# Writing out the expert loop of TensorE's program in a two-layer decoder trunk

## The diff under test

TensorE's program of the first pass has all eight experts written out. Its second pass, and all passes of the other engines, keep the loop.

```diff
@@ -2201,9 +2201,13 @@
                     index(q, 0)
                     turn_in(NE * q)
                 expert(q, 0)
-                with pe.Fori(1, NE - 1) as e:
-                    expert(q, e)
-                expert(q, NE - 1)
+                if q == 0:
+                    for e in range(1, NE):
+                        expert(q, e)
+                else:
+                    with pe.Fori(1, NE - 1) as e:
+                        expert(q, e)
+                    expert(q, NE - 1)
                 down(q, NE - 1, 1, last=True)
```

## The program it belongs to

```python
def swiglu(h, w1, w3, w2):
    a = jax.nn.silu(jnp.einsum('bsd,df->bsf', h, w1)) * jnp.einsum('bsd,df->bsf', h, w3)
    return jnp.einsum('bsf,fd->bsd', a, w2)

def moe_swiglu(h, w_router, w1, w3, w2):
    logits = jnp.einsum('bsd,de->bse', h, w_router).astype(jnp.float32)
    top_val, top_idx = lax.top_k(logits, TOP_K)
    top_gate = jax.nn.softmax(top_val, axis=-1)
    gates = jnp.sum(jax.nn.one_hot(top_idx, N_EXPERTS, dtype=jnp.float32)
                    * top_gate[..., None], axis=-2).astype(h.dtype)
    y = jnp.zeros_like(h)
    for e in range(N_EXPERTS):
        y = y + gates[..., e:e + 1] * swiglu(h, w1[e], w3[e], w2[e])
    return y
```

## The kernel as it stood

| | before |
|---|---|
| median of 3 runs | 1440.62 us (1439.87 to 1440.96) |
| the profiled execution: its time | 1439.34 us |
| the profiled execution: its span | 1437.5 us |
| TensorE matmuls busy | 1384.7 us, 96% of the span |
| TensorE weight loads busy (beside matmuls) | 791.6 us, 55% |
| VectorE, ScalarE, GpSimd busy | 394.7, 295.8, 20.5 us |
| mean granted TensorE clock | 0.982 |
| DMA | 438.65 MB, mean 305 GB/s |
| of that, instruction queue q8 | 1.98 MB in 121 packets |

### One profiled run, no edit

One profiled execution on the slowest core, in us unless ns is written; L12 is line 12 of the kernel. 1 busy time (PEld: TensorE's weight loads), 2 busy tenths in 40 slices (PEclk: granted clock), 3 DMA queues, 4 the chain that ended last, 5 costly groups with the idle time before them and its releaser, 6 DMA issues.

```text
span 1437.5 us, 32279 instructions
## 1 busy us (share of the span) xinstructions
PE 1384.7 (96%) x14785; PEld 791.6 (55%) x14785; DVE 394.7 (27%) x660; ACT 295.8 (21%) x463; POOL 20.5 (1%) x22
## 2 busy tenths in 40 slices
PE   9999999999999799999899989989989999999997
PEld 7998888888886633444434424334343442443444
DVE  6985755444476300100101101000010010110101
ACT  7644543334387200001000000000100100000000
POOL 0000000000000000000000000000000000000000
PEclk9999999999999899999999999999999999999999
DMA  9610755554342779999999989999999999999991
GB/s 359 217 59 5 257 202 213 195 203 157 118 172 103 292 278 401 394 413 387 409 355 401 399 344 385 397 366 395 386 376 370 397 400 354 395 398 413 397 395 48
DMA packets 102424, 438.65 MB, mean 305 GB/s; under 512 B 5264, under 2 KB 6800, under 8 KB 102288
## 3 DMA queue, kind: packets, MB, share of 16 engines
q1 hardware_dynamic: 98960, 426.11, 75.7%
q0 software_dynamic: 2336, 8.39, 2.1%
q10 hardware_dynamic: 992, 2.05, 0.4%
HBM read 431.29 MB, written 5.24 MB: 304 GB/s over the span
## 4 chain that ended last, share of the span: by engine, by line
PE 89%; issue 7%; DVE 3%; ACT 1%; DMA 1%; POOL 0%; POOLq 0%; DVEq 0%; ACTq 0%
PE ps L2147 39%; PE ps L2168 18%; PE ps L287 9%; PE ps L289 9%; PE ps L288 9%; PE ps L1000 1%; DMA out<-arena,slot_tok 1%; PE ps L2129 0%; PE ps L849 0%; PE ps L1197 0%; PE ps L2120 0%; PE ps L348 0%; DVE small L1425 0%; PE ps L1569 0%; DVE hTlo L331 0%
## 5 line engine op out<-in xcount | busy, mean ns | idle before, releaser
L2147 PE MATMUL ps<-wide_whi,arena 128*32 128x448 f32 x2304 | 225.1, 539 | 0.0
L2147 PE MATMUL ps<-raw,arena 128*32 128x448 f32 x2304 | 221.1, 542 | 0.0
L2147 PE MATMUL ps<-wide_wlo,arena 128*32 128x448 f32 x1536 | 159.6, 566 | 25.4 <-issue 25.4
L2008 DVE TENSOR_TENSOR arena<-arena,ps 128x448 f32<-128x448 f32 x48 | 26.9, 616 | 532.6 <-PE ps L2147 532.6
L276 DVE TENSOR_TENSOR wlo<-raw,whi 128x2048 fp32r<-128x2048 f32 (+2 forms) x70 | 151.1, 2196 | 50.5 <-ACT whi L270 50.4
L2147 PEld LDWEIGHTS ps<-wide_whi,arena 128*32 128x32 f32 x2304 | 73.2, 110 | 143.3 <-issue 143.3
L2147 PEld LDWEIGHTS ps<-raw,arena 128*32 128x32 f32 x2304 | 72.6, 110 | 142.8 <-issue 141.5
L270 ACT CAST whi<-raw 128x2048 fp32r<-128x2048 f32 (+2 forms) x70 | 125.0, 1838 | 42.8 <-PE ps L289 36.8
L287 PE MATMUL ps<-whi,hThi 128*128 128x512 f32 (+1 forms) x336 | 131.0, 390 | 0.3 <-DVE hTlo L331 0.3
L288 PE MATMUL ps<-wlo,hThi 128*128 128x512 f32 (+1 forms) x336 | 129.2, 384 | 0.0
L289 PE MATMUL ps<-whi,hTlo 128*128 128x512 f32 (+1 forms) x336 | 129.1, 384 | 0.0
(11 more groups left out here) (316 smaller groups left out, 1208.7 us busy)
## 6 DMA issues: line engine op xcount, KB each, us to landing
raw<-in_od_moe_w SPq DMA_DIRECT2D x48, 1792.0 KB, 9.8
wide_whi<-in_od_moe_w SPq DMA_DIRECT2D x48, 1792.0 KB, 11.1
wide_wlo<-in_od_moe_w SPq DMA_DIRECT2D x32, 1792.0 KB, 10.4
raw<-in_od_moe_w SPq DMA_DIRECT2D x24, 2048.0 KB, 14.6
raw<-in_ev_ffn_w SPq DMA_DIRECT2D x21, 2048.0 KB, 7.7
wide_wlo<-in_od_moe_w SPq DMA_DIRECT2D x16, 2048.0 KB, 10.9
wide_whi<-in_od_moe_w SPq DMA_DIRECT2D x16, 1024.0 KB, 13.0
wide_whi<-in_od_moe_w SPq DMA_DIRECT2D x8, 2048.0 KB, 9.7
```

Of the source, the lines that this page charges most:

```text
L2008: dve.tensor_tensor(gated[:, g], silu3[:, g], H3S[g][:, 0:SN], ALU.mult).then_inc(h_gated, 1)
L2147: ins = pe.matmul(to[g][strip(j), 0:SN].rearrange("p (b i) -> p b i", i=SW), xT[:, k, strip(g)], w[:, kk, j], start=k == 0, stop=k == KD - 1)
```

## Timing with the edit

Faster: a run takes 2.5% less time than it did.

| | before | after |
|---|---|---|
| median | 1440.55 us (1439.87 to 1440.96, 4 runs) | 1404.76 us (1403.78 to 1406.72, 4 runs) |
| span of the profiled execution | 1437.5 us | 1404.8 us |
| TensorE matmuls busy | 1384.7 us | 1376.5 us |
| time that TensorE waited for nothing shown ("issue"), experts' stage | 25.4 us in five pauses | none |
| instruction queue q8 | 121 packets, 1.98 MB | 113 packets, 1.85 MB |

The ratio after to before is 0.9754 (95% interval 0.9737 to 0.9771): the change takes 35.8 us off, 2.5%. The profiled execution of after was itself the longest of its four (1406.72 us).

A forecast was written before the change was run, and what follows sets the result against it. TensorE sets the pace in the experts' stage. Pauses and slow clock, 25.4 + 5 x 1.51 = 32.9 us off 1440.6, give 1407.7 us; with a little given back by transfers, 1408.5 us, range 1405 to 1419.

The forecast's parts named there:

- the pauses are the loop's jumps: TensorE, experts' stage: five "issue" pauses, 25.4 us together, are the five jumps back of a loop run six times.
- a pause is the fetch of the body's instructions: At each jump back of TensorE's expert loop, the body's instructions have to come anew; at most 5.2 us each.
- written-out code would run without pauses: Expert changes 0 to 1 and 6 to 7, already straight code, keep TensorE busy throughout; the others should look the same.
- The rival that straight code runs dry too: One more pause with slow start, once in each of six written experts: 1447 us; slower was given 0.01.
- The slow clock behind a pause: The 384 matmuls behind a pause take 37.59 us instead of 36.08: 1.51 us each time, five times.
- the transfers would give a little back: Weights' transfers: gapless experts want 399 GB/s with little room and might eat the buffers' lead; a few us in the range.
- the instruction bytes stay the same: TensorE's instruction fetch: bytes unchanged by writing out, since the loop's body is fetched each time.

## Review

### Why the prediction was right, and its size a little short

The main cause of the measured 35.8 us: TensorE, which sets the pace of the experts' stage, stood still for about 5.1 us at each of the loop's five jumps back, waiting for the instructions at a far target, and ran on a slow clock behind each. Written out, its program ran through every change of expert without a pause, and both are gone. The shares are 25.4 us of pauses and 10.2 us of slow clock, by the chains of the two profiles.

**That the pauses are the loop's jumps: right.** The prediction read it from five pauses for six trips. The record of the jump instruction in TensorE's sequencer, 6.0 us in the median, shows it directly. With two experts in the body, and so two jumps, the kernel took 1419.5 us with two pauses.

**That a pause is the fetch of the body's instructions: right.** In the trace of the kernel before a 16 KB packet of instructions falls into each of the five jumps, and the jump ends 1.4 to 1.5 us after the packet. A hint at the head of the body, which names the jump, cut it to 0.36 us with the loop kept and left no packet inside it, and the kernel took 1411.1 us; six jumps to a target one instruction away left the written-out kernel at 1404.8 us. The loop of the dense layer ahead, with some 310 matmul and weight-load records in its body, agrees: its jumps take 0.2 us in the same trace, and no packet moves on q8 during them.

**That written-out code would run without pauses: right.** All seven changes of expert do, the two that were straight code before and the five that had the jump. The rival that straight code runs dry too, at 1447 us, did not come.

**The slow clock behind a pause: mis-sized.** The prediction took 1.51 us from the one pause that it looked at, and 7.6 us for five. The five cost 1.51, 2.76, 1.64, 2.75 and 1.55 us, together 10.2 us: two sorts, and the one looked at was the cheapest. Its own rows held a dearer one: behind the second pause they have 24.92 us for 233 matmuls, where 36.08 us for 384 makes 21.9. In the 3 us behind the first the granted clock was 0.52, and then 1.00; behind the second it was 0.50 for 3 us and 0.61 for 3 us more (windows as in the profile: length, busy of the five engines, granted clock, DMA share, GB/s):

```profile
835.00:838.00 3.00, 2.87 (x16) 0.82 (x20) 0.00 (x0) 0.00 (x0) 0.00 (x0) 0.50 1.01 423
838.00:841.00 3.00, 3.00 (x24) 0.86 (x20) 0.00 (x0) 0.00 (x0) 0.00 (x0) 0.61 0.30 123
```

With the right term the sum is 35.6 us and 1405.0 us, against 1404.76 measured and 1408.5 forecast.

**That the transfers would give a little back: wrong, they gave back nothing.** The forecast added some 0.8 us, and held its range open to 1419 us, for a rate of 399 GB/s. The kernel after moved 404 to 406 GB/s in every window of 100 us from 640 to 1340 us, TensorE never waited for a transfer, and the only sign of the tighter supply is that an up transfer lands 13 to 14 us after its issue instead of 10 to 11, ahead of a use that the eight buffers put some 32 us off (seven units of 4.5 to 4.7 us, an estimate from 36.08 us for eight up units). In the kernel before the transfers had caught up after each pause: behind the first one the rate fell from 421 to 213 GB/s, while SyncE waited for TensorE to free buffers (one wait of 10.6 us), and in the 9 to 10 us behind each of the other four it was 187 to 242 GB/s.

**That the instruction bytes stay the same: nearly.** They fell from 1.98 to 1.85 MB, eight packets of 16 KB; that is too little to matter beside 438 MB. Which eight are saved stays open.

### What to carry to other kernels

Where a profile puts idle time of the pacing engine down to "issue" at a loop's head, look at the duration of the jump itself in that engine's sequencer, and for an instruction packet (queue q8 in the DMA view) inside it: here 0.2 us was a jump to a near target, and 6.0 us one that waited for such a packet. Here it was paid once per jump (25.4 us for five, 10.4 us for two), and it grew with the DMA traffic (2.5 us of pause at 22 GB/s, 5.1 us at 418). What helped here were fewer jumps (the loop written out, 1404.8 us; two experts in the body, 1419.5 us) and the hint (1411.1 us), against 1441. A pause cost more than its length: five of 25.4 us had 10.2 us of slow clock behind them, from 1.51 to 2.76 us each, so take that term from all pauses.

### What the runs showed of the hardware that was not expected

- The jump that ends the experts' body took 6.0 us with weights moving at 418 GB/s. With the up weights' transfers cut to 128 numbers per partition, and 22 GB/s moving at the jump, it took 3.4 us. A taken jump to a near target took 0.2 us. In both cases one packet of instructions falls into each of the five jumps; it starts 3.4 to 3.7 us after the sequencer reaches the jump with the weights moving, and 1.0 to 1.1 us without. The near jumps of the kernel before took 207 to 234 ns where the jump was taken and 76 ns where it was not.
- The hinted loop had a pause just behind its exit: 3.57 us, twelve matmul records into the next expert, where the loop without the hint has none.
- What a pause costs beyond its length comes in steps and not by length. Behind pauses of 4.9 to 5.2 us it was 1.51 to 1.64 us three times and 2.55 to 2.76 us four times, the two of the loop with two experts in its body among these. With the weights quiet a pause of 2.85 us was followed by a granted clock of 1.00 and cost 0.2 us; one of 2.32 us was followed by 0.66 and 0.77 in the next two stretches of 3 us and cost 1.9 us. What decides between the steps stays open.
